# Attention operands turned by VectorE blocks and transfers in place of TensorE transposes

## The edit

The transposes of queries, keys and softmax weights leave TensorE. VectorE turns the 32x32 blocks within the normalised or exponentiated tile, and 16 transfers a tile move the blocks: from SyncE's queue for queries (and differential keys), in front of a weight load, from GpSimd's queue for the softmax weights. The copies out of PSUM go. The query norm weights are multiplied into the key norm weights once, so that only keys are scaled. The steps of a head are moved to later groups, and some of a head fall into the next chunk (g = NG + ...). The chunks of the rest are unchanged.

```diff
--- before.py
+++ after.py
@@ -55,9 +55,9 @@
     LEAVES = ((0, 1), (2, 2))
     LATE = (4, 5, 6, 9, 10, 11, 12, 13, 14)
 
-    DIFF_PE = ({0: "turn", 1: "scores", 5: "wT", 6: "o"}, {7: "turn", 8: "scores", 12: "wT", 13: "o"})
-    DIFF_ACT = ({3: "turned", 6: "exp", 9: "out"}, {10: "turned", 12: "exp", 15: "out"})
-    DIFF_DVE = ({4: "scores", 6: "w", 7: "wT"}, {11: "scores", 12: "w", 14: "wT"})
+    DIFF_PE = ({1: "scores", 10: "o"}, {8: "scores", 17: "o"})
+    DIFF_ACT = ({3: "turned", 6: "exp", 13: "out"}, {10: "turned", 13: "exp", 19: "out"})
+    DIFF_DVE = ({4: "scores", 6: "w"}, {12: "scores", 13: "w"})
 
 
 
@@ -147,7 +147,8 @@
         wa_raw = cut(3584, KT * RANK).rearrange("p (k n) -> p k n", k=KT)
 
         s_qn, s_qT = cut(0, 256), cut(256, 256)
-        s_s, s_p, s_pT = cut(512, 384), cut(896, 384), cut(1280, 384)
+        s_s, s_p, s_pT = cut(512, 384), cut(896, 384), cut(3332, 384)
+        s_pB, s_qB = cut(2948, 384), cut(1920, 256)
         s_sm = small[:, 0:16]
         s_sq = cut(1664, 256)
         k_n = cut(0, 512)
@@ -161,10 +162,12 @@
         d_sq = cut(0, 512)
         d_qn, d_kn = cut(512, 256), cut(768, 256)
         d_qT = cut(1024, 256)
-        d_kT = cut(1536, 256)
+        d_kT, d_kTs = cut(1280, 256), cut(1536, 256)
+        d_qkB = d_sq
         d_s = cut(1792, 768)
         d_p = cut(2560, 768)
         d_w, d_wT = cut(3328, 384), cut(3712, 384)
+        d_wB = d_p[:, 0:384]
         d_osq = cut(4096, 256)
         d_sm = small[:, 32:64]
 
...
@@ -359,6 +362,29 @@
                 cols = slice(base, base + size)
                 sp.dma_start(x_in_sb[:, :, cols], x[0, :, cols].rearrange("(t p) n -> p t n", p=P)
                              ).then_inc(x_in[i], 16)
+
+            def move_blocks(src, dst, done):
+
+                out_ = dst.rearrange("p (k n) -> p k n", n=P)
+                in_ = src.rearrange("p (k n) -> p k n", n=P)
+                for a in range(4):
+                    for b in range(4):
+                        sp.dma_start(out_[b * 32:(b + 1) * 32, :, a * 32:(a + 1) * 32],
+                                     in_[a * 32:(a + 1) * 32, :, b * 32:(b + 1) * 32]).then_inc(done, 16)
+
+            def move_q(layer, i):
+                u = layer * 8 + i
+                sp.wait_ge(S["turned_q"], u + 1)
+                if u:
+                    sp.wait_ge(S["scores"], u)
+                move_blocks(s_qB, s_qT, S["moved_q"])
+
+            def move_qk(layer, head):
+                u = layer * 8 + head
+                sp.wait_ge(DF["turned_qk"], u + 1)
+                if u:
+                    sp.wait_ge(DF["scores"], u)
+                move_blocks(d_qkB, cut(1024, 512), DF["moved_qk"])
...
@@ -375,6 +401,10 @@
                         n = group(layer, j, g)
                         if n in (5, 7, 9, 11):
                             x_piece((n + 5) // 2)
+                        if J_SWA <= j < J_SWA + 8 and g == 5:
+                            move_q(layer, j - J_SWA)
+                        if J_DIFF <= j < J_DIFF + 4 and g in (2, 9):
+                            move_qk(layer, (j - J_DIFF) * 2 + (g == 9))
                         if n >= 4:
                             weights(layer, j, g)
                 for c in range(PAIRS):
@@ -433,7 +463,7 @@
 
             def move_blocks(src, dst, done):
 
-                out_ = dst.rearrange("p (k n) -> p k n", k=8)
+                out_ = dst.rearrange("p (k n) -> p k n", n=P)
                 for a in range(4):
                     for b in range(4):
                         pool.dma_start(out_[b * 32:(b + 1) * 32, :, a * 32:(a + 1) * 32],
@@ -450,6 +480,20 @@
...
+
+            def move_p(layer, i):
+                u = layer * 8 + i
+                pool.wait_ge(S["turned_p"], u + 1)
+                if u:
+                    pool.wait_ge(S["o"], u)
+                move_blocks(s_pB.rearrange("p (k n) -> p k n", k=3), s_pT, S["moved_p"])
+
+            def move_w(layer, head):
+                u = layer * 8 + head
+                pool.wait_ge(DF["turned_w"], u + 1)
+                if u:
+                    pool.wait_ge(DF["o"], u)
+                move_blocks(d_wB.rearrange("p (k n) -> p k n", k=3), d_wT, DF["moved_w"])
 
             def load_x(layer, c):
                 f = layer * PAIRS + c
@@ -495,8 +539,12 @@
...
                 move_rx(layer, 1)
+                for i in range(8):
+                    move_p(layer, i)
                 for i in range(6):
                     move_y(layer, i)
+                    for head in range(2 * i, 2 * i + 2 if i < 4 else 2 * i):
+                        move_w(layer, head)
                 load_x(layer, 0)
                 for c in range(PAIRS):
                     if c + 1 < PAIRS:
@@ -604,9 +652,6 @@
                 if g == 1:
                     act.wait_ge(S["ssq"], u + 1)
                     rsqrt(s_sm[:, 2:4], s_sm[:, 0:2], P, S["rstd"], u + 1)
-                if g == 7:
-                    act.wait_ge(S["turned"], u + 1)
-                    act.activation(s_qT, M[0][:, 0:256], ACT.Copy, scale=par[:, layer, Q_SQ:Q_SQ + 1]).then_inc(S["qT"], 1)
                 if g == 10:
                     act.wait_ge(S["neg"], u + 1)
                     act.activation(s_p[:, 0:P], s_s[:, 0:P], ACT.Exp, bias=s_sm[:, 6:7],
@@ -650,11 +695,14 @@
                     act.wait_ge(DF["ssq"], u + 1)
                     rsqrt(d_sm[:, 8:16], d_sm[:, 0:8], DK, DF["rstd"], u + 1)
                 if s == "turned":
-                    act.wait_ge(DF["turned"], u + 1)
-                    act.activation(d_qT, M[0][:, 0:256], ACT.Copy, scale=par[:, layer, Q_DQ:Q_DQ + 1])
-                    act.activation(d_kT, M[0][:, 256:512], ACT.Copy, scale=par[:, layer, Q_DK:Q_DK + 1]).then_inc(DF["qkT"], 1)
+                    act.wait_ge(DF["moved_qk"], (u + 1) * MOVES * 16)
+                    if u:
+                        act.wait_ge(DF["scores"], u)
+                    act.activation(d_kTs, d_kT, ACT.Copy, scale=par[:, layer, Q_DK:Q_DK + 1]).then_inc(DF["kT"], 1)
                 if s == "exp":
                     act.wait_ge(DF["neg"], u + 1)
+                    if u:
+                        act.wait_ge(DF["moved_w"], u * MOVES * 16)
                     for c in range(2):
                         b = c * 384
                         act.activation(d_p[:, b:b + P], d_s[:, b:b + P], ACT.Exp,
@@ -846,8 +894,12 @@
                             i = j - J_DIFF
                             for h in range(2):
                                 diff(layer, i * 2 + h, DIFF_ACT[h].get(g))
-                            if g == 4 or g == 14 and i < 3:
-                                diff(layer, i * 2 + (1 if g == 4 else 2), "norm")
+                            if i:
+                                diff(layer, i * 2 - 1, DIFF_ACT[1].get(NG + g))
+                            if g == 5 or g == 14 and i < 3:
+                                diff(layer, i * 2 + (1 if g == 5 else 2), "norm")
+                        if j == J_DIFF + 4:
+                            diff(layer, 7, DIFF_ACT[1].get(NG + g))
                         if j == J_OUT - 2 and 6 <= g < 6 + NF:
                             sums_hi(layer, g - 6)
                         if j == J_OUT - 1 and g >= 7:
@@ -1085,6 +1137,10 @@
                         ins = dve.tensor_scalar(s_qn[:, t * P:(t + 1) * P], Y[:, t, col:col + P],
                                                 s_sm[:, 2 + t:3 + t], None, ALU.mult)
                     ins.then_inc(S["qn"], 1)
+                    dve.wait_ge(S["qn"], u + 1)
+                    if u:
+                        dve.wait_ge(S["moved_q"], u * MOVES * 16)
+                    dve.transpose(s_qB, s_qn).then_inc(S["turned_q"], 1)
                 if g == 9:
                     dve.wait_ge(S["scores"], u + 1)
                     dve.scalar_tensor_tensor(out=s_s, in0=dist_swa[:, :], scalar=par[:, layer, Q_SLOPE + i:Q_SLOPE + i + 1],
@@ -1096,14 +1152,15 @@
...
+                        dve.wait_ge(S["moved_p"], u * MOVES * 16)
+                    dve.transpose(s_pB, s_p).then_inc(S["turned_p"], 1)
                     dve.wait_ge(S["sink"], u + 1)
                     dve.tensor_tensor(s_sm[:, 12:14], s_sm[:, 8:10], s_sm[:, 10:12], ALU.add).then_inc(S["den"], 1)
                     dve.wait_ge(S["den"], u + 1)
                     dve.reciprocal(s_sm[:, 12:14], s_sm[:, 12:14]).then_inc(S["rden"], 1)
-                if g == 12:
-                    dve.wait_ge(S["pT"], u + 1)
-                    dve.tensor_copy(s_pT, M[2][:, 0:384]).then_inc(S["pTc"], 1)
-                if g == 15:
+                if g == NG + 3:
                     dve.wait_ge(S["o"], u + 1)
                     dve.wait_ge(S["rden"], u + 1)
                     for t in range(T):
...
@@ -1176,6 +1235,8 @@
                                 src[:, t, :].rearrange("p (c n) -> p c n", c=2),
                                 d_sm[:, b + 2 * t:b + 2 * t + 2].unsqueeze(2).to_broadcast([P, 2, DK]), ALU.mult)
```

(67 more changed lines are left out.)

## The program it belongs to

```python
for layer in range(DEPTH):                       # DEPTH = 2
    h = rms_norm(x, norm_w[layer])
    proj = einsum('bsd,de->bse', h, w_in[layer])
    ...
    # B: per head, 128-token blocks with the block before
    q = rms_norm(q, q_norm_w) * HEAD_DIM ** -0.5
    k = rms_norm(k, k_norm_w)
    s = q @ k.T - slope * dist                   # masked outside the window
    p = exp(s - m) / (sum(exp(s - m)) + exp(sink - m))
    o = p @ v
    # C: per head, two maps of 64 features each
    q = rms_norm(q, q_norm_w) * DIFF_DQK ** -0.5
    k = rms_norm(k, k_norm_w)
    p = softmax(q @ k.T - slope * dist)          # causal, for c = 0, 1
    w = p[:, :, 0] - lam * p[:, :, 1]
    o = rms_norm(w @ v, out_norm_w) * (1.0 - lambda_init)
    ...
    x = x + einsum('bse,ed->bsd', y * silu(gate), w_out[layer])
```

## Where the time went without the edit

| what | value |
|---|---|
| time, median of 3 runs | 2827.49 us (2826.73 to 2829.3) |
| span of the profiled execution | 2828.2 us |
| TensorE matmul busy | 2820.0 us (100% of the span) |
| VectorE busy | 1952.7 us (69%) |
| ScalarE busy | 1512.0 us (53%) |
| GpSimd busy | 275.3 us (10%) |
| granted TensorE clock, all 40 slices | 9 tenths or more |
| chain that ended last | TensorE 98%, VectorE 1%, DMA 1% |
| packets of SyncE's queue | 61.9% of 16 DMA engines' span |
| packets of GpSimd's queue | 3.4% |

### Its profile

How to read it: one execution, slowest core, us unless ns; L and a number is a source line. 1 busy time by engine, 2 the same in 40 slices (tenths; PEclk the granted TensorE clock), 3 DMA queues, 4 the chain that set the end, 5 groups by cost and what they waited for, 6 DMA issues and landing times.

```text
span 2828.2 us, 34002 instructions
## 1 busy us (share of the span) xinstructions
PE 2820.0 (100%) x13015; PEld 2315.2 (82%) x13015; DVE 1952.7 (69%) x2595; ACT 1512.0 (53%) x2115; POOL 275.3 (10%) x469
## 2 busy tenths in 40 slices
PE   9999999999999999999999999999999999999999
PEld 7788888888888888888887888888888888888887
DVE  6785555555666568889976755655556674788888
ACT  6454545555556556555654544455555555664544
POOL 2000110000112110211230001100001121100000
PEclk9999999999999999999999999999999999999999
DMA  8566666666666676777775666666666666766665
GB/s 245 175 200 180 180 187 188 183 184 180 190 181 181 195 230 198 222 242 229 232 223 177 196 177 186 186 184 183 184 185 186 179 187 193 224 204 227 230 218 176
DMA packets 295155, 559.04 MB, mean 198 GB/s; under 512 B 23672, under 2 KB 28416, under 8 KB 294992
## 3 DMA queue, kind: packets, MB, share of 16 engines
q1 hardware_dynamic: 272848, 525.40, 61.9%
q0 software_dynamic: 17456, 29.34, 3.4%
q10 hardware_dynamic: 4688, 2.13, 0.3%
HBM read 535.81 MB, written 8.39 MB: 192 GB/s over the span
## 4 chain that ended last, share of the span: by engine, by line
PE 98%; DVE 1%; DMA 1%; issue 0%; ACT 0%; SPq 0%; DVEq 0%
PE main L1512 77%; PE mixer L1512 20%; DMA w_raw<-in_w_out 0%; PE mixer L1542 0%; DVE w_lo L918 0%; PE mixer L1740 0%; DMA mix_Y<-in_x 0%; PE mixer L1697 0%; DVE mix_Y L914 0%; PE mixer L1724 0%; PE mixer L1687 0%; PE mixer L1760 0%; PE mixer L1725 0%; DVE w_lo L895 0%; ACT w_hi L547 0%
## 5 line engine op out<-in xcount | busy, mean ns | idle before, releaser
L1512 PE MATMUL main<-w_hi,act 128*128 128x512 f32 x6296 | 2027.9, 394 | 0.4 <-DVE w_lo L895 0.4
L1512 PEld LDWEIGHTS main<-w_hi,act 128*128 128x128 f32 x6296 | 1183.0, 188 | 252.9 <-issue 5.6
L1512 PE MATMUL main<-w_lo,act 128*128 128x512 f32 x3148 | 1226.8, 390 | 0.0
L895 DVE TENSOR_TENSOR w_lo<-w_raw,w_hi 128x1024 fp32r<-128x1024 f32 x672 | 812.4, 1225 | 560.5 <-ACT w_hi L547 558.0
L547 ACT ACTIVATE w_hi<-w_raw 128x1024 fp32r<-128x1024 f32 x672 | 695.1, 1055 | 377.6 <-DMA w_raw<-in_w_in 375.0
L1512 PEld LDWEIGHTS main<-w_lo,act 128*128 128x128 f32 x3148 | 592.1, 188 | 117.6
L688 ACT ACTIVATE w_hi<-w_raw 128x1024 fp32r<-128x1024 f32 x320 | 330.8, 1054 | 289.4 <-DVE w_raw L909 143.0
L918 DVE TENSOR_TENSOR w_lo<-w_raw,w_hi 128x1024 fp32r<-128x1024 f32 x320 | 378.1, 1219 | 43.5 <-ACT w_hi L688 39.6
L1512 PE MATMUL mixer<-w_hi,act 128*128 128x512 f32 x920 | 300.2, 389 | 1.7 <-DVE w_lo L918 1.7
L439 POOL DMA_DIRECT2D act_T<-blocks x304 | 174.8, 583 | 1146.0 <-DVE blocks L1215 1137.7
L1512 PEld LDWEIGHTS mixer<-w_hi,act 128*128 128x128 f32 x920 | 172.7, 188 | 38.8 <-DVE w_lo L918 2.9
(11 more groups left out here) (280 smaller groups left out, 1864.0 us busy)
## 6 DMA issues: line engine op xcount, KB each, us to landing
w_raw<-in_w_in SPq DMA_DIRECT2D x736, 512.0 KB, 3.6
w_raw<-in_w_out SPq DMA_DIRECT2D x256, 512.0 KB, 4.2
act_T<-blocks POOLq DMA_DIRECT2D x304, 32.0 KB, 3.4
out<-mix POOLq DMA_DIRECT2D x7, 1024.0 KB, 6.3
mix<-in_x POOLq DMA_DIRECT2D x4, 1024.0 KB, 7.3
mix<-out POOLq DMA_DIRECT2D x4, 1024.0 KB, 8.2
mix_Y<-in_x SPq DMA_DIRECT2D x7, 512.0 KB, 7.7
mix_Y<-blocks POOLq DMA_DIRECT2D x64, 32.0 KB, 3.2
```

Source lines behind the costliest of these rows:

```text
L895: dve.tensor_tensor(w_lo[:, n % RAW, :, :], w_raw[:, n % RAW, :, :], w_hi[:, n % HI, :, :].bitcast(F32), ALU.subtract).then_inc(w_lo_ready, 1)
L1512: return pe.matmul(out_, lhsT, rhs, start=start, stop=stop, skip_group_check=True)
```

## Timing with the edit

Slower: a run takes 7.9% more time than it did.

| kernel | median | runs | against the runs of before beside it |
|---|---|---|---|
| before | 2827.11 us | 2825.83 to 2829.3 | |
| after | 3051.53 us | 3049.0 to 3053.01 | 1.0792 (95%: 1.0777 to 1.0808) |

The change makes the kernel 7.9% slower, by 224 us, although TensorE runs 192 products fewer. First the page of the kernel after: busy times, granted clock in tenths by slice, chain that ended last, costliest groups, and DMA issues.

A forecast was written before the change was run, and what follows sets the result against it. The prediction took TensorE to bound the kernel everywhere: 2827.5 us, less 24 us for removed transposes, plus 4 us of stalls from SyncE's moves, gave about 2807 us, range 2799 to 2824 us.

The forecast's parts named there:

- TensorE sets the time, and a transpose is worth 0.12 us: Whole kernel: TensorE busy 2820.0 of 2828.2 us; removing 192 transposes at 0.12 us each saves about 23 us, perhaps 26.
- GpSimd's moves of the softmax weights are covered by the groups between softmax and product: Attention chunks: 16 transfers a tile, 9.3 us in all, covered by three or four 2.75 us groups plus VectorE's lead.
- The load on VectorE and ScalarE costs little: VectorE trades a PSUM copy for a block transpose, ScalarE loses copies; neither is full, so little cost, no figure given.
- SyncE's move fits into the slack of the weights, with 4 us of stalls in all: SyncE's 32 moves: 16 issues of 0.37 us delay the next weight load 5.9 us; stalls total about 4 us.
- 1.6 us of spare time: Weight slack left beyond SyncE's moves, for waiting on the norm, small packets before the weights and the mixers' own steps.
- The slack of 7.5 us: Weight slots: 13.8 us from freeing to use, of which landing, rounding and subtracting take 3.6, 1.06 and 1.23 us.
- The way to the other side: SyncE's 32 moves each make weights 1.5 us late, 48 us together, about 2851 us; slower by over 0.2%: chance 0.11.

## Afterwards

### Why the prediction was wrong

The main cause: SyncE loads all weights from one queue in order, and the change puts 32 waits, each with 16 issues, in front of weight loads. For a differential head SyncE first stood 8.8 us in the mean until VectorE had turned the block, and then issued for 10.3 us. No weights were sent in those 19 us, while TensorE uses up a group in about 2.75 us, only six are in stock, and each has to land and be rounded first. TensorE then stood 9.2 us a head for keys that ScalarE could not scale before it had rounded the late weights. With 16 such transfers issued at the same places into space that nobody reads, and queries and keys turned on TensorE, the kernel took 3039.05 us against 2874.41 us without them; the full change took 3051.53 us. The Trainium skill states in "DMA: Bandwidth & Descriptors", section "Anatomy of one DMA — SWDGE (gpsimd) path", that a semaphore wait of a transfer is served on the issuing sequencer before dispatch (the section is on GpSimd's transfers, here it is SyncE's); by that rule everything behind such a wait stands too, and the trace agrees, with 140.7 us of SyncE's standing and ScalarE's wait for weights up from 375 to 613 us.

- **TensorE sets the time, and a transpose is worth 0.12 us.** This was right. With only the softmax weights taken off TensorE, the same softmax step (its reduction) of the first and the last of eight sliding-window heads lies 322.5 us apart, against 325.1 us before: 2.6 us for 3 transposes in each of 7 chunks, 0.12 us each. For the transposes of the differential heads no run shows it: their gain is nowhere seen apart from new waits.
- **GpSimd's moves of the softmax weights are covered by the groups between softmax and product.** This was right. With no move left on SyncE, TensorE never waited for a moved softmax weight.
- **The load on VectorE and ScalarE costs little.** This was too kind. The kernel with only the softmax weights taken off TensorE took 2835.48 us where 96 transposes fewer should have given 2816 us. Ten waits of 0.5 to 0.8 us a layer for VectorE's half of the weights stand in its differential chunks and none in the kernel before; the distance over five chunks of gated outputs is 245.7 us there against 239.4 us. The trace shows squares and softmax steps of two heads in one group; that these shifted places are the reason was read from the trace and not tried alone.
- **SyncE's move fits into the slack of the weights, with 4 us of stalls in all.** This is the step that failed, in two terms of the hold. The issue was sized by the row of a weight load, 0.37 us, but a block transfer takes 0.60 us, and they start 0.64 us apart, so 10.3 us for a move instead of 5.9. The wait for the norm was put into 1.6 us of spare time and was 8.8 us in the differential heads and 5.8 us in four of the 16 sliding-window heads. In place of 4 us the moves cost 38.9 us for the 16 sliding-window heads and 177 us for the 16 differential ones (2835.48, 2874.41 and 3051.53 us with none, the first, and both). With the 8 us that the kernel without any of them already lost, that is the whole loss of 224 us.
- **The slack of 7.5 us** (7.9 by the numbers it was taken from) was about right; what broke it is the sum of wait and issues. Issues alone, 10.3 us for 12 sliding-window moves, left TensorE waiting at most 0.9 us. The wait alone, 9.3 us and one transfer of 0.5 us in place of 16 (the blocks are then left unplaced), gave 2887.93 us, and the loss was nearly gone. With 5.8 us of wait and 10.3 us of issues TensorE stood 5.5 to 6.8 us, with 8.8 and 10.3 us it stood 9.2 us. From these four I estimate that a hold of about 10 us is free, and that each microsecond more is one that TensorE stands.
- **The way to the other side.** The forecast named the right mechanism, moves that wait for VectorE, then issue, and so make their weights late, but at 1.5 us a move and 2851 us. The size did not hold: 2.4 us a move in the mean in the sliding-window heads and 11 us in the differential ones.
- **What follows from idle time.** TensorE's busy time rose to 2850.1 us from 2820.0 us with less to do, since it works at 1.2 GHz for about 5 us after each long wait. Between 810 and 995 us the mean granted clock was 0.84. No term of the sum had this. At half speed 5 us do the work of 2.5, so I estimate 9.2 + 2.5 = 11.7 us a differential head, near the 11 us measured.
- **Another queue is no cure here.** With the same 16 transfers issued by GpSimd the kernel took 2972.58 us. The weights came in time there, but the 16 issues and the landing made the path from norm to scores too long: ScalarE stood 131.1 us in all, up to 11.7 us a head, at the key copy, in front of weights it should have rounded. So the path has a price of its own, 98 us, and the two prices overlap: with the path free and the queue held the kernel took 3039.05 us. The small packets are not at fault: with one transfer in place of 16 there were 52600 packets under 512 B in place of 89208, the weights of the differential chunks landed no faster (5.1 against 5.0 us), and the loss was still nearly gone.

### What to carry to other kernels

Before work is put into a queue that also prefetches, add the wait in front of it and all its issues. Hold that sum against the slack of the prefetch: the time from the freeing of a slot to its use, less landing and rounding. Here a hold of about 10 us cost next to nothing and one of 19 us cost 11 us. Take the issue time from a transfer of the same kind, not from the large load beside it, and count the issues, since 16 small ones cost what one large one does not. Place the work where its input is ready: moves for which SyncE did not wait cost almost nothing. Putting the differential moves later in SyncE's order was not tried.

### What was not expected of the hardware

- A transfer of a 32-row block within the on-chip memory held SyncE for 0.60 us (median of 512) and landed 1.8 us after issue; a whole 128x512 tile in one transfer held it for 0.47 us and landed in 2.3 us, and a 512 KB load of weights held it for 0.37 us. GpSimd took 0.55 us for a block. Issuing, not moving, is the cost of small blocks: 16 blocks of 16 KB cost 10.3 us, the same bytes in one transfer 0.5 us. The Trainium skill says in "DMA: Bandwidth & Descriptors", section "Issuing engines are not separate DMA queues", that the time to initiate is usually small beside the transfer; for 16 issues of 0.64 us against a landing of 1.8 us it is not so here.
- One idle stretch of 5.5 us in a sliding-window chunk (until 738.75 us) was enough for the clock to be at 0.50 from 739 to 744 us, while the 0.5 to 0.8 us waits of the kernel without SyncE's moves left the clock of its differential chunks at 1.00.
